# Routing of a two-layer mixture-of-experts step: the pick of a group and of two experts in another form, and one load of the memory tokens moved

## The chip, the cores and the metric

The kernel runs on one core of a Trainium2 chip. The metric is the time of the program on the device in microseconds (us). The core has a matrix engine (TensorE, PE in the rows; PEld is its load of weights), VectorE (DVE), ScalarE (ACT), GpSimd (POOL) and SyncE (SP). DMAs are issued by SP, ACT and POOL; in the rows SPq and ACTq are the issues of SP and ACT.

## The reference, cut to what matters

One inference step of a decoder trunk with two layers, for 512 prompt tokens and 8 sample tokens together, all in float32. Each layer is mixer, output projection, LayerNorm, mixture of experts, LayerNorm. The change is in the choice of the experts and in a load that the second layer's memory attention needs.

```
lg = xt @ w_group + b_group                      # 4 groups
g = argmax(lg);  p_g = softmax(lg)[g]
le_g = (xt @ w_router + b_router)[g]             # the 4 experts of that group
vals, idx = top_k(le_g, 2);  wk = softmax(vals) * p_g
y = sum over the 2 chosen experts of wk * expert(xt)      # 16 experts, SwiGLU, width 256
mem_k, mem_v = split(mem_prompt @ w_mem_kv[layer])        # 256 memory tokens
```

## The kernel before, in words

The 520 tokens lie as NT = 5 tiles of 128 partitions (the fifth holds the 8 sample tokens). The program is a row of blocks; all engines meet at the end of each block. The blocks that matter here come once for each layer l:

- `output_and_norm(l)`: output projection, residual and LayerNorm of the five tiles, their transposes into XT, and the 20 router logits of each token from XT. The semaphore `lgt_ready` reaches 2l + 2 when the last logits are computed. Meanwhile SP loads: LayerNorm rows (GB), w13 of experts 0 and 3, in layer 0 `MEMT1` (the transposed memory tokens, 1 MB), then w2 of the four experts that have fixed places. Once the last projection is done it loads, in layer 0, the two halves of the second layer's memory weights (`WM1`, 1 MB each), and w13 of experts 1 and 2 (2 MB each).
- `route(l, R)`: VectorE alone computes the choice, step by step. `link` puts a semaphore between one VectorE instruction and the next, so those run strictly one after another. From the logits `LG` (5 tiles x 20) it makes the one-hot choices `MS` (5 x 16, first, second, and their sum), then the running sums over tiles `OTH`. TensorE multiplies `OTH` and `MS` with constant matrices: the result in bank 4 is each expert's count (L1175), that in bank 3 each token's rank within its expert (L1176 and L1179). VectorE waits for the count (`rk_ready`), sorts the experts by it (`KEY`, L1262 on), and works out a row for each token and choice (`SLU`, L1292). With SLU, GpSimd scatters the tokens in ten indirect DMAs to `XS` (L1209). In layer 0, TensorE also makes the keys and values of the second layer's memory attention, in four pieces of eight products each (`memory(n)`, L1166): piece 0 ahead of the counts, pieces 1 to 3 behind the ranks; ScalarE copies them out and SP stores them.
- `experts(l)`: ScalarE waits until all ten scatters have landed (`xs_out`), then loads rows from XS (L1398); TensorE turns them and multiplies. SP issues the loads of the remaining experts' weights when the first rows have landed.

What the steps of the choice are before: one `pick` over all 100 logits at once, in fours, finds the largest of each four and its one-hot (five linked instructions of 100 elements); with it the group and the best expert of each group are known together. The best experts are then masked and a second `pick` of five instructions of 80 elements finds the second best of every group. Two products with the chosen group give MS. The exponentials and weights (`WT2`) are computed after SLU, while GpSimd issues its scatters. The count goes out on `rk_in` 2l + 1 ahead of the four running sums, which end in `rk_in` 2l + 2.

Of the kernel before, what the change touches and what calls it, by code (L numbers as in the profile page):

```python
# [76 lines left out]
def _constants():  # L77
# [19 lines left out]
    add("iota4", np.tile(np.arange(4)[None, :], (P, 5 * NT)))  # L97
# [33 lines left out]
def build(nc, I, O, stop=None):  # L131
    ctx = ExitStack()
    with ctx:
# [894 lines left out]
        MEMT1 = at("MEMT1", 114688, [P, KC, NMEM])  # L1028
        MKN1 = xt_flat[:, 3 * D:3 * D + 512].rearrange("p (t n) -> p t n", t=MT)

        def output_and_norm(l):

            with ExitStack() as st:
# [8 lines left out]
                with nc.Block() as block:  # L1042
                    @block.sync
                    def _(sp):
                        for c, name in enumerate(("ln_mix_g", "ln_mix_b")):
                            sp.dma_start(GB[:, c, :], I[name][l:l + 1, :].broadcast_to([P, D])).then_inc(ln_in, 16)
                        for e in (0, 3):
                            load_w13(sp, l, e, e)
                        if l == 0:
                            sp.dma_start(MEMT1[:, :, :], I["memT"]).then_inc(mem1_x, 16)  # L1050
                        for e in range(FIXED):
                            load_w2(sp, l, e, e)
                        sp.wait_ge(mm_ready, m0 + NT)
# [89 lines left out]
        def route(l, R):  # L1143

            LG, GHV, T4, O5, M5, O4, M4, MS, OTH, RK, SW2, SLU, WT2, OV, OVF, ELF, EL, SORT, OH, KEY, BC, EXP = (
                R[n] for n in ("LG", "GHV", "T4", "O5", "M5", "O4", "M4", "MS", "OTH", "RK", "SW2", "SLU", "WT2", "OV", "OVF", "ELF", "EL",
# [3 lines left out]
            with nc.Block() as block:  # L1152
# [9 lines left out]
                def _(pe):  # L1162
# [11 lines left out]
                    pe.wait_ge(rk_in, 2 * l + 1)  # L1174
# [3 lines left out]
                    pe.wait_ge(rk_in, 2 * l + 2)  # L1178
# [12 lines left out]
                def _(act):  # L1191
                    act.wait_ge(rt_exp, 2 * l + 1)
                    nc.scalar.activation(T4[:, 0, :, :], T4[:, 0, :, :], ACT.Exp).then_inc(rt_exp, 1)
# [19 lines left out]
                def _(dve):  # L1213
                    def link(ins):
                        dve_chain.link(dve, ins)
                    tt, ts, stt, red = nc.vector.tensor_tensor, nc.vector.tensor_scalar, nc.vector.scalar_tensor_tensor, nc.vector.tensor_reduce

                    def pick(out, x, m, tmp, first):

                        fours = lambda v: v.rearrange("p (g k) -> p g k", k=4)  # L1220
                        shape = [P, m.shape[1], 4]
                        link(red(m, fours(x), AX.X, ALU.max))
                        link(tt(fours(tmp), fours(x), m.unsqueeze(2).broadcast_to(shape), ALU.is_equal))
                        link(stt(tmp, tmp, -99.0, const("iota4")[:, 0:4 * m.shape[1]], ALU.mult, ALU.add))
                        link(red(first, fours(tmp), AX.X, ALU.min))
                        link(tt(fours(out), fours(tmp), first.unsqueeze(2).broadcast_to(shape), ALU.is_equal))

                    nc.vector.memset(OTH[:, 0, :], 0.0)
# [6 lines left out]

                    one, two, x4 = O5[:, 0, :], O4[:, 0, :], O4[:, 1, :]
                    top, low = M5[:, 0, :], M4[:, 0, :]
                    by_tile = lambda v: v.rearrange("p (t e) -> p t e", t=NT)
                    pick(one, LG[:, :, :].rearrange("p t e -> p (t e)"), top, O5[:, 1, :], M5[:, 1, :])
                    group = by_tile(one)[:, :, 0:4]  # L1240
                    tt(GHV[:, :, :], group, by_tile(const("valid"))[:, :, 0:4], ALU.mult)
                    link(stt(by_tile(x4), by_tile(one)[:, :, 4:20], -1e30, LG[:, :, 4:20], ALU.mult, ALU.add))
                    pick(two, x4, low, O4[:, 2, :], M4[:, 1, :])
                    for q, hot in enumerate((by_tile(one)[:, :, 4:20], by_tile(two))):
                        last = tt(MS[:, q, :, :].rearrange("p t (g k) -> p t g k", g=4), hot.rearrange("p t (g k) -> p t g k", g=4),
                                  GHV[:, :, :].unsqueeze(3).broadcast_to([P, NT, 4, 4]), ALU.mult)
                    link(last)
                    link(tt(MS[:, 2, :, :], MS[:, 0, :, :], MS[:, 1, :, :], ALU.add))
                    red(OTH[:, NT, :], MS[:, 2, :, :].rearrange("p t e -> p e t"), AX.X, ALU.add).then_inc(rk_in, 1)
                    for t in range(NT - 1):  # L1250
                        last = tt(OTH[:, t + 1, :], OTH[:, t, :], MS[:, 2, t, :], ALU.add)
                        if t < NT - 2:
# [40 lines left out]
                    dve.wait_ge(slot_ready, l + 1)  # L1293

                    tt(T4[:, 0, :, :], LG[:, :, 0:4], by_tile(top)[:, :, 0:1].broadcast_to([P, NT, 4]), ALU.subtract).then_inc(rt_exp, 1)
                    link(tt(T4[:, 1, :, :], by_tile(low), by_tile(top)[:, :, 1:5], ALU.subtract))
                    link(tt(T4[:, 1, :, :], T4[:, 1, :, :], group, ALU.mult))
                    red(SW2[:, 0, :], T4[:, 1, :, :], AX.X, ALU.add).then_inc(rt_done, 1)
# [9 lines left out]
                    dve.wait_ge(rt_exp, 2 * l + 2)  # L1308
                    link(red(SW2[:, 3, :], T4[:, 0, :, :], AX.X, ALU.add))
                    link(nc.vector.reciprocal(SW2[:, 3, :], SW2[:, 3, :]))  # L1310
                    dve.wait_ge(rt_done, 2 * l + 2)
                    link(ts(SW2[:, 1, :], SW2[:, 0, :], 1.0, None, ALU.add))
                    link(nc.vector.reciprocal(SW2[:, 1, :], SW2[:, 1, :]))
                    link(tt(WT2[:, 0, :], SW2[:, 1, :], SW2[:, 3, :], ALU.mult))
                    link(tt(WT2[:, 1, :], WT2[:, 0, :], SW2[:, 0, :], ALU.mult))
# [144 lines left out]
        def extra_tiles(l, R):  # L1460
# [54 lines left out]
            def on_act(act):  # L1515
# [14 lines left out]
                nc.scalar.activation(R["SW2"][0:1, 3, 0:1], R["SW2"][0:1, 3, 0:1], ACT.Copy).then_inc(y_all, 1)  # L1530
# [120 lines left out]
        def feed_forward(l):  # L1651
            here = [WRING * 24576 + 2048]

            def t(name, shape, dt=F32):
# [3 lines left out]
            R = dict(LG=t("LG", [P, NT, 20]), GHV=t("GHV", [P, NT, 4]), T4=t("T4", [P, 2, NT, 4]), O5=t("O5", [P, 2, NT * 20]), M5=t("M5", [P, 2, NT * 5]),  # L1658
                     O4=t("O4", [P, 3, NT * 16]), M4=t("M4", [P, 2, NT * 4]), MS=t("MS", [P, 3, NT, NE]), OTH=t("OTH", [P, NT + 1, NE]), RK=t("RK", [P, 2, NT, NE]),
# [1004 lines left out]
```

## Time and profile before

| | |
|---|---|
| median of 3 runs | 1322.12 us (1319.05 to 1322.39) |
| the profiled execution, its own time | 1322.12 us |
| its span, first to last instruction | 1320.3 us |
| TensorE busy | 1101.7 us, 83% of the span |
| VectorE busy | 395.9 us, 30% |
| mean granted TensorE clock | 0.912 of full |

A share of busy time says little of the stretch that the change touches: there TensorE and VectorE each wait for the other, and the stretch has to be read instruction by instruction.

### The profile page before, as it was taken

To read this page: it belongs to the slowest core of one execution; us is meant where nothing else is said; L and a number is where in the kernel's file an instruction comes from. 1 tells how busy PE (TensorE), PEld (TensorE's weight loads), DVE (VectorE), ACT (ScalarE), POOL (GpSimd) and SP (SyncE) were. 2 spreads that over 40 slices of the span, in tenths; PEclk is the share of its full clock that TensorE was granted. 3 is DMA by queue.
4 is the path that set the end of the run, shared out by engine and by line. 5 is a ranking of instruction groups with operands and counts; after the bars stand their busy time and mean duration, and the time that the engine had idled before them with its cause. 6 is when DMAs were issued, how large, how long until landed. Compare 5 with 4: busy or idle time off the path is not lost. (4 is left out here: it accounts for less than half of the span.)

```text
span 1320.3 us, 22081 instructions
## 1 busy us (share of the span) xinstructions
PE 1101.7 (83%) x8836; PEld 689.5 (52%) x8836; DVE 395.9 (30%) x1034; ACT 259.8 (20%) x686; POOL 57.7 (4%) x75
## 2 busy tenths in 40 slices
PE   7899999968994999917999888998876993699860
PEld 5688888854454333306887755554543442233210
DVE  2132223333534111136010023344333336011118
ACT  2122222113011111133110022223342101111014
POOL 4000000000002000030000000000000002000012
PEclk9999999979998899968999889999877997799885
DMA  9944442155626999999999955999623704899934
GB/s 335 407 151 120 120 120 81 45 172 227 272 103 246 343 400 410 339 337 319 356 351 351 340 178 186 351 358 353 251 106 119 287 0 186 312 374 374 420 127 187
DMA packets 131414, 333.91 MB, mean 253 GB/s; under 512 B 9951, under 2 KB 67472, under 8 KB 121710
## 3 DMA queue, kind: packets, MB, share of 16 engines
q1 hardware_dynamic: 115630, 274.98, 57.8%
q0 software_dynamic: 9200, 34.39, 6.6%
q10 hardware_dynamic: 6480, 23.10, 4.5%
q8 instruction: 71, 1.16, 0.3%
q14 instruction: 33, 0.27, 0.1%
HBM read 288.25 MB, written 44.19 MB: 252 GB/s over the span
## 5 line engine op out<-in xcount | busy, mean ns | idle before, releaser
L1359 PE MATMUL bank<-W,XT 128*32 128x512 f32 x1408 | 160.9, 610 | 6.3 <-DMA W<-in_w13f 3.9
L2141 PE MATMUL bank<-XT,W 128*128 128x260 f32 x448 | 113.1, 409 | 4.7 <-DVE CAT L2399 3.2
L1071 PE MATMUL bank<-WOUT,CAT 128*128 128x512 f32 x256 | 111.6, 594 | 0.0
L2141 PEld LDWEIGHTS bank<-XT,W 128*128 128x128 f32 x448 | 88.5, 203 | 27.6 <-issue 8.2
L1359 PEld LDWEIGHTS bank<-W,XT 128*32 128x32 f32 x1408 | 44.9, 113 | 106.8 <-issue 103.2
L485 PE MATMUL bank<-XT,WH 128*128 128x260 f32 x448 | 100.0, 384 | 0.0
L485 PEld LDWEIGHTS bank<-XT,WH 128*128 128x128 f32 x448 | 84.5, 190 | 13.3
L485 PE MATMUL bank<-WH,XT 128*128 128x256 f32 x384 | 84.0, 379 | 0.0
L1381 PE MATMUL bank<-WD,GT 128*32 128x512 f32 x704 | 80.0, 595 | 1.6 <-DVE GT L1455 1.6
L1071 PEld LDWEIGHTS bank<-WOUT,CAT 128*128 128x128 f32 x256 | 48.0, 190 | 57.9 <-issue 57.8
L485 PEld LDWEIGHTS bank<-WH,XT 128*128 128x128 f32 x384 | 72.5, 190 | 10.0 <-issue 0.4
L1348 PE MATMUL bank<-C,CAT 128*128 128x128 f32 x176 | 25.8, 293 | 42.0 <-DMA CAT<-XS 42.0
L1447 DVE TENSOR_TENSOR XT<-bank,XT 128x256 f32<-128x256 f32 x22 | 9.3, 424 | 161.0 <-ACT XT L1422 161.0
L1992 PE MATMUL bank<-PGS,QD 128*32 128x128 f32 x1536 | 48.6, 279 | 6.1 <-DMA PGS<-in_KP 6.1
L1348 PEld LDWEIGHTS bank<-C,CAT 128*128 128x128 f32 x176 | 20.3, 148 | 59.2 <-DMA CAT<-XS 42.5
L2081 PE MATMUL bank<-PGS,CAT 128*32 128x384 f32 x512 | 47.3, 491 | 4.2 <-DMA PGS<-in_VP 4.2
L1992 PEld LDWEIGHTS bank<-PGS,QD 128*32 128x32 f32 x1536 | 41.5, 112 | 14.1 <-issue 12.6
L2141 PE MATMUL bank<-WV,XT 128*128 128x256 f32 x192 | 45.8, 394 | 1.7 <-ACT XT L987 1.7
L1381 PEld LDWEIGHTS bank<-WD,GT 128*32 128x32 f32 x704 | 20.8, 109 | 45.7 <-issue 43.7
L1209 POOL DMA_INDIRECT XS<-X,SLU x20 | 19.0, 949 | 524.8 <-DVE SLU L1292 519.3
L2141 PEld LDWEIGHTS bank<-WV,XT 128*128 128x128 f32 x192 | 36.8, 196 | 8.0 <-ACT XT L987 1.8
L1422 ACT ACTIVATE XT<-bank 128x256 f32<-128x256 f32 x22 | 8.5, 385 | 157.9 <-PE bank L1359 157.9
(401 smaller groups left out, 1275.5 us busy)
## 6 DMA issues: line engine op xcount, KB each, us to landing
W<-in_w13f SPq DMA_DIRECT2D x32, 2048.0 KB, 12.7
PGS<-in_KP SPq DMA_DIRECT2D x128, 384.0 KB, 5.2
PGS<-in_VP SPq DMA_DIRECT2D x128, 384.0 KB, 5.2
WD<-in_w2f SPq DMA_DIRECT2D x32, 1024.0 KB, 13.6
WH<-in_w_a SPq DMA_DIRECT2D x13, 1024.0 KB, 11.1
CAT<-XS ACTq DMA_DIRECT2D x22, 512.0 KB, 10.0
XS<-CAT POOLq DMA_DIRECT2D x19, 512.0 KB, 15.5
WOUT<-in_w_out SPq DMA_DIRECT2D x4, 2048.0 KB, 13.1
```

Of the source, the lines that this page charges most:

```text
L485: last = nc.tensor.matmul(PB[u["bank"]][:, 0:u["w"]], u["lhsT"](w, k), u["rhs"](w, k), start=(k == 0), stop=(k == KC - 1))
L1071: last = nc.tensor.matmul(PB[2 * (i % 2) + c][:, :], CAT[:, k, t * P:(t + 1) * P], w_out(c)[:, k, :], start=(k == 0), stop=(k == KC - 1))
L1209: nc.gpsimd.indirect_dma_start(XS, bass.IndirectOffsetOnAxis(ap=SLU[0:rows(t), q, t:t + 1], axis=0), X[0:rows(t), t, :], None).then_inc(xs ...
L1348: last = nc.tensor.transpose(PB[k // 4][:, (k % 4) * P:(k % 4 + 1) * P], XG[:, g % 3, k * P:(k + 1) * P], ident)
L1359: last = nc.tensor.matmul(PB[2 + g % 2][32 * j:32 * j + 32, :], XGT[:, g % 2, k, 32 * j:32 * j + 32], W13[:, LANES[l][g][j] % WRING, k, :] ...
L1381: last = nc.tensor.matmul(PB[5 + c][32 * j:32 * j + 32, :], GT[:, g % 2, k, 32 * j:32 * j + 32], WD2[:, LANES[l][g][j] % WRING, k, c * 512 ...
L1422: nc.scalar.activation(SIL[:, g % 2, :], PB[2 + g % 2][:, 0:FE], ACT.Silu).then_inc(s_ready, 1)
L1447: nc.vector.tensor_tensor(GA[:, g % 2, :], PB[2 + g % 2][:, FE:2 * FE], SIL[:, g % 2, :], ALU.mult).then_inc(g_ready, 1)
L1992: last = nc.tensor.matmul(bank[32 * j:32 * j + 32, q * P:(q + 1) * P], QD[:, i, 4 * g + j, :], page[:, j, i, :], start=(i == 0), stop=(i = ...
L2081: last = nc.tensor.matmul(PB[6 + c][32 * j:32 * j + 32, 0:384], weight, v, start=(p == 0), stop=(p == PAGES))
L2141: last = nc.tensor.matmul(PB[u["bank"]][0:u["m"], 0:u["w"]], u["lhsT"](w, k), u["rhs"](w, k), start=(k == 0), stop=(k == KC - 1))
```

## The change

1. **The choice.** The group is picked first (five linked instructions on 5 x 4 elements), its exponential is computed on ScalarE and VectorE waits for it, the four logits of the chosen group are gathered by a product and a strided sum, and then the best and the second best of these four are picked (five instructions each on 5 x 4 elements). MS is made with four linked products in place of two unlinked ones. The first running sum starts from a zeroed row as before, but there are now five sums in a chain, the last of which is the count; the separate sum for the count (L1249) goes, and one `rk_in` stands for both.
2. **The weights WT2** are computed before the wait for the count instead of behind SLU.
3. **MEMT1** gets its place in XT instead of a place of its own, and so its load is issued at the end of SP's part in `output_and_norm(0)`, after a wait for the last logits, behind the loads of WM1 and of w13 of experts 1 and 2.
4. The constant `iota4` shrinks from 100 to 20 columns, and a scratch column is another one.

```
-        MEMT1 = at("MEMT1", 114688, [P, KC, NMEM])
+        MEMT1 = xt_flat[:, 0:2048].rearrange("p (k n) -> p k n", k=KC)
...
                         for e in (0, 3):
                             load_w13(sp, l, e, e)
-                        if l == 0:
-                            sp.dma_start(MEMT1[:, :, :], I["memT"]).then_inc(mem1_x, 16)
...
                         for e in (1, 2):
                             load_w13(sp, l, e, e)
+                        if l == 0:
+                            sp.wait_ge(lgt_ready, 2)
+                            sp.dma_start(MEMT1, I["memT"]).then_inc(mem1_x, 16)
...
-                    pe.wait_ge(rk_in, 2 * l + 1)
+                    pe.wait_ge(rk_in, l + 1)
                     nc.tensor.matmul(PB[4][:, 0:NE], const("ones"), OTH[:, NT, :], start=True, stop=True).then_inc(rk_ready, 1)
                     nc.tensor.matmul(PB[3][:, 0:NT * NE], const("before"), MS[:, 2, :, :].rearrange("p t e -> p (t e)"),
                                      start=True, stop=False)
-                    pe.wait_ge(rk_in, 2 * l + 2)
...
+                    def pick(out, x, m, tmp):
+
+                        link(red(m, x, AX.X, ALU.max))
+                        link(tt(tmp, x, m.unsqueeze(2).broadcast_to(four), ALU.is_equal))
+                        link(stt(tmp, tmp, -99.0, iota, ALU.mult, ALU.add))
+                        link(red(SW2[:, 5, :], tmp, AX.X, ALU.min))
+                        link(tt(out, tmp, SW2[:, 5, :].unsqueeze(2).broadcast_to(four), ALU.is_equal))
...
+                    pick(GH[:, :, :], LG[:, :, 0:4], SW2[:, 4, :], T4[:, :, 1, :])
+                    tt(T4[:, :, 0, :], LG[:, :, 0:4], SW2[:, 4, :].unsqueeze(2).broadcast_to(four), ALU.subtract).then_inc(rt_exp, 1)
+                    dve.wait_ge(rt_exp, 2 * l + 2)
+                    link(red(SW2[:, 3, :], T4[:, :, 0, :], AX.X, ALU.add))
+                    link(nc.vector.reciprocal(SW2[:, 3, :], SW2[:, 3, :]))
+                    link(tt(T4[:, :, :, :], LG[:, :, 4:20].rearrange("p t (g k) -> p t g k", g=4),
+                            GH[:, :, :].unsqueeze(3).broadcast_to([P, NT, 4, 4]), ALU.mult))
+                    link(red(LEG[:, 0, :, :], T4[:, :, :, :].rearrange("p t g k -> p t k g"), AX.X, ALU.add))
+                    pick(HK[:, 0, :, :], LEG[:, 0, :, :], SW2[:, 1, :], LEG[:, 2, :, :])
+                    link(stt(LEG[:, 1, :, :], HK[:, 0, :, :], -1e30, LEG[:, 0, :, :], ALU.mult, ALU.add))
+                    pick(HK[:, 1, :, :], LEG[:, 1, :, :], SW2[:, 2, :], LEG[:, 2, :, :])
+                    tt(SW2[:, 0, :], SW2[:, 2, :], SW2[:, 1, :], ALU.subtract).then_inc(rt_done, 1)
+                    for q in range(2):
+                        link(tt(MS[:, q, :, :].rearrange("p t (g k) -> p t g k", g=4), GH[:, :, :].unsqueeze(3).broadcast_to([P, NT, 4, 4]),
+                                HK[:, q, :, :].unsqueeze(2).broadcast_to([P, NT, 4, 4]), ALU.mult))
+                        link(tt(MS[:, q, :, :], MS[:, q, :, :], const("valid").rearrange("p (t e) -> p t e", t=NT), ALU.mult))
                     link(tt(MS[:, 2, :, :], MS[:, 0, :, :], MS[:, 1, :, :], ALU.add))
-                    red(OTH[:, NT, :], MS[:, 2, :, :].rearrange("p t e -> p e t"), AX.X, ALU.add).then_inc(rk_in, 1)
-                    for t in range(NT - 1):
+                    link(nc.vector.memset(OTH[:, 0, :], 0.0))
+                    for t in range(NT):
                         last = tt(OTH[:, t + 1, :], OTH[:, t, :], MS[:, 2, t, :], ALU.add)
...
                     last.then_inc(rk_in, 1)
+                    dve.wait_ge(rt_done, 2 * l + 2)
+                    link(ts(SW2[:, 1, :], SW2[:, 0, :], 1.0, None, ALU.add))
+                    link(nc.vector.reciprocal(SW2[:, 1, :], SW2[:, 1, :]))
+                    link(tt(WT2[:, 0, :], SW2[:, 1, :], SW2[:, 3, :], ALU.mult))
+                    tt(WT2[:, 1, :], WT2[:, 0, :], SW2[:, 0, :], ALU.mult)
                     dve.wait_ge(rk_ready, 2 * l + 1)
...
```

## Rows read from the trace of the kernel before

**Rows 1.** The page: the span, and output projection's group (busy, mean, idle before).

```profile
span 1320.3 us, 22081 instructions
...
L1071 PE MATMUL bank<-WOUT,CAT 128*128 128x512 f32 x256 | 111.6, 594 | 0.0
```

**Rows 2.** Timeline, layer 0: start us, us, engine, line, what [idle before].

```profile
396.24 0.23 PE L1090 MATMUL bank<-C,LT 20*128 20x20 f32 x1 [0.36 <-ACT LT L1117]
...
396.97 3.69 PE L1166 MATMUL bank<-CAT,MEMT 128*128 128x256 f32 x16 [0.50 <-PEq L1042]
...
397.68 0.26 DVE L1222 TENSOR_REDUCE M<-LG 128x25 f32<-128x100 f32 x1
...
401.59 0.29 DVE L1249 TENSOR_REDUCE OTH<-MS 128x16 f32<-128x80 f32 x1
401.79 0.80 DVE L1251 TENSOR_TENSOR OTH<-OTH,MS 128x16 f32<-128x16 f32 x4
...
401.93 0.40 PE L1175 MATMUL bank<-OTH,C 128*128 128x16 f32 x2 [1.27 <-DVE OTH L1249]
...
402.50 0.16 DVE L1262 SCALAR_TENSOR_TENSOR KEY<-bank,C 128x12 f32<-128x12 f32 x1
...
408.58 0.17 DVE L1292 CAST SLU<-SW 128x10 uint32<-128x10 f32 x1
...
420.35 0.95 POOL L1209 DMA_INDIRECT XS<-X,SLU  x1 [0.30 <-issue]
426.88 1.31 ACTq L1398 DMA_DIRECT2D CAT<-XS  x3
```

**Rows 3.** Timeline, the same places in layer 1.

```profile
1101.72 0.26 DVE L1222 TENSOR_REDUCE M<-LG 128x25 f32<-128x100 f32 x1
...
1105.98 0.61 PE L1175 MATMUL bank<-OTH,C 128*128 128x16 f32 x2 [5.46 <-DVE OTH L1249]
...
1106.62 0.17 DVE L1262 SCALAR_TENSOR_TENSOR KEY<-bank,C 128x12 f32<-128x12 f32 x1
```

**Rows 4.** Timeline, layer 0: what small steps of the choice take.

```profile
399.79 0.24 DVE L1223 TENSOR_TENSOR O<-O,M 128x80 f32<-128x80 f32 x1
...
408.79 0.18 DVE L1295 TENSOR_TENSOR T<-LG,M 128x20 f32<-128x20 f32 x1
...
409.00 0.22 ACT L1193 ACTIVATE T<-T 128x20 f32<-128x20 f32 x1 [10.96 <-DVE T L1295]
...
412.17 0.28 DVE L1312 TENSOR_SCALAR SW<-SW 128x5 f32<-128x5 f32 x1
412.48 0.19 DVE L1313 RECIPROCAL SW<-SW 128x5 f32<-128x5 f32 x1
```

**Rows 5.** SP's issues (start, us), and issues by size with us to landing.

```profile
325.38 0.43 SPq L1020 DMA_DIRECT2D W<-in_w13f  x1
325.85 0.57 SPq L1050 DMA_DIRECT2D MEMT<-in_memT  x1
...
W<-in_w13f SPq DMA_DIRECT2D x1, 2048.0 KB, 15.4
...
DMA to landing us min/median/max: 6.7/12.0/17.4
...
388.65 0.45 SPq L1020 DMA_DIRECT2D W<-in_w13f  x1
...
W<-in_w13f SPq DMA_DIRECT2D x1, 2048.0 KB, 16.8
```

**Rows 6.** Windows: us, busy PE, PEld, DVE, ACT, POOL, clock, DMA, GB/s; a timeline row.

```profile
1104.00:1105.00 1.00, 0.00 (x0) 0.00 (x0) 0.86 (x5) 0.00 (x0) 0.00 (x0) 0.86 0.00 0
...
430.09 1.97 PE L1348 MATMUL bank<-C,CAT 128*128 128x128 f32 x8 [16.16 <-DMA CAT<-XS]
...
435.00:436.00 1.00, 1.00 (x12) 0.21 (x8) 0.00 (x0) 0.00 (x0) 0.00 (x0) 0.65 0.87 344
```

**Rows 7.** Waits between 300 and 360 us: who waited for whom, total, times, longest.

```profile
DVE X L1135 <- DMA GBM<-in_ln_mix_b: 6.7, 1, 6.7
```

More of the change, by code:

```diff
@@ L96, in _constants @@
     add("map2", (row >= H) * 1.0)
-    add("iota4", np.tile(np.arange(4)[None, :], (P, 5 * NT)))
+    add("iota4", np.tile(np.arange(4)[None, :], (P, NT)))
     add("past", np.tile(OVR * np.arange(7)[None, :], (P, 1)))
@@ L1143, in route @@
         def route(l, R):
-            LG, GHV, T4, O5, M5, O4, M4, MS, OTH, RK, SW2, SLU, WT2, OV, OVF, ELF, EL, SORT, OH, KEY, BC, EXP = (
-                R[n] for n in ("LG", "GHV", "T4", "O5", "M5", "O4", "M4", "MS", "OTH", "RK", "SW2", "SLU", "WT2", "OV", "OVF", "ELF", "EL",
+            LG, GH, T4, LEG, HK, MS, OTH, RK, SW2, SLU, WT2, OV, OVF, ELF, EL, SORT, OH, KEY, BC, EXP = (
+                R[n] for n in ("LG", "GH", "T4", "LEG", "HK", "MS", "OTH", "RK", "SW2", "SLU", "WT2", "OV", "OVF", "ELF", "EL",
                                "SORT", "OH", "KEY", "BC", "EXP"))
@@ L1192, in _ @@
                     act.wait_ge(rt_exp, 2 * l + 1)
-                    nc.scalar.activation(T4[:, 0, :, :], T4[:, 0, :, :], ACT.Exp).then_inc(rt_exp, 1)
+                    nc.scalar.activation(T4[:, :, 0, :], T4[:, :, 0, :], ACT.Exp).then_inc(rt_exp, 1)
                     act.wait_ge(rt_done, 2 * l + 1)
@@ L1216, in _ @@
                     tt, ts, stt, red = nc.vector.tensor_tensor, nc.vector.tensor_scalar, nc.vector.scalar_tensor_tensor, nc.vector.tensor_reduce
[L1218 to L1228, printed above, removed]
+                    iota = const("iota4").rearrange("p (t k) -> p t k", t=NT)
+                    four = [P, NT, 4]
+                    def pick(out, x, m, tmp):
[4 more added lines that the diff above has]
+                        link(tt(out, tmp, SW2[:, 5, :].unsqueeze(2).broadcast_to(four), ALU.is_equal))
                     nc.vector.tensor_copy(BC[:, :, 0:FIXED], places[:, :, 0:FIXED])
@@ L1234, in _ @@
                     link(last)
[L1236 to L1247, printed above, removed]
+                    pick(GH[:, :, :], LG[:, :, 0:4], SW2[:, 4, :], T4[:, :, 1, :])
@@ L1248, in _ @@
                     link(tt(MS[:, 2, :, :], MS[:, 0, :, :], MS[:, 1, :, :], ALU.add))
-                    red(OTH[:, NT, :], MS[:, 2, :, :].rearrange("p t e -> p e t"), AX.X, ALU.add).then_inc(rk_in, 1)
-                    for t in range(NT - 1):
+                    link(nc.vector.memset(OTH[:, 0, :], 0.0))
+                    for t in range(NT):
                         last = tt(OTH[:, t + 1, :], OTH[:, t, :], MS[:, 2, t, :], ALU.add)
-                        if t < NT - 2:
+                        if t < NT - 1:
@@ L1292, in _ @@
                     nc.vector.tensor_copy(SLU[:, :, :], SW2[:, 0:2, :]).then_inc(slot_ready, 1)
[L1293 to L1298, printed above, removed]
                     link(tt(SORT[:, 0, :, :], OH[:, :, :].rearrange("p e q -> p q e"), const("iotaov")[:, FIXED:NE].unsqueeze(1).broadcast_to(square), ALU.mult))
@@ L1307, in _ @@
                     link(nc.vector.tensor_copy(EL[:, :], ELF[:, 0:OVER]))
[L1308 to L1315, printed above, removed]
         def experts(l, R):
@@ L1529, in on_act @@
                 tiles(act, count, done, body)
-                nc.scalar.activation(R["SW2"][0:1, 3, 0:1], R["SW2"][0:1, 3, 0:1], ACT.Copy).then_inc(y_all, 1)
+                nc.scalar.activation(R["SW2"][0:1, 5, 0:1], R["SW2"][0:1, 5, 0:1], ACT.Copy).then_inc(y_all, 1)
             def on_dve(dve):
@@ L1657, in t @@
                 return at(f"{name}_{l}", where, shape, dt)
-            R = dict(LG=t("LG", [P, NT, 20]), GHV=t("GHV", [P, NT, 4]), T4=t("T4", [P, 2, NT, 4]), O5=t("O5", [P, 2, NT * 20]), M5=t("M5", [P, 2, NT * 5]),
-                     O4=t("O4", [P, 3, NT * 16]), M4=t("M4", [P, 2, NT * 4]), MS=t("MS", [P, 3, NT, NE]), OTH=t("OTH", [P, NT + 1, NE]), RK=t("RK", [P, 2, NT, NE]),
+            R = dict(LG=t("LG", [P, NT, 20]), GH=t("GH", [P, NT, 4]), T4=t("T4", [P, NT, 4, 4]), LEG=t("LEG", [P, 3, NT, 4]),
+                     HK=t("HK", [P, 2, NT, 4]), MS=t("MS", [P, 3, NT, NE]), OTH=t("OTH", [P, NT + 1, NE]), RK=t("RK", [P, 2, NT, NE]),
                      SW2=t("SW2", [P, 6, NT]),
```

## The prediction

> **What bounds the kernel now.** I read the page first. TensorE is busy 83% of the time, and its large groups, such as the output projection, stand with no idle time before them [rows 1]. So the change can matter only where TensorE has little to do, and that is the routing block, once in each layer. There I read the timeline, instruction by instruction, over 396 to 432 us in layer 0 and over 1100 to 1136 us in layer 1.
>
> The reader is to see one chain in layer 0 [rows 2]. VectorE starts its first maximum at 397.68. It hands over the count at 401.88 (401.59 + 0.29), and TensorE multiplies it from 401.93 for 0.40. VectorE starts the sort (KEY) at 402.50, as its four running sums end, and works without a break until SLU at 408.58. GpSimd then issues its ten scatters, the last at 420.35 for 0.95, and ScalarE can load the first rows of the experts at 426.88. Nothing of the experts' work starts before that, not even the loads of their further weights, which SP holds back until the first rows have landed. So whatever moves KEY moves all that follows, by the same amount. Layer 1 repeats this [rows 3]: first maximum 1101.72, count on TensorE 1105.98 for 0.61, KEY 1106.62, which here follows the end of the count (1106.59) by 0.03. From first maximum to KEY it is 4.82 us in layer 0 and 4.90 in layer 1. What I need is this distance after the change, and whether TensorE can take the count when VectorE has it.
>
> **The choice, on VectorE.** Prices [rows 4]: a linked instruction of 80 elements is 0.24 + 0.03 to the next = 0.27. The 0.03 is the gap between 412.17 + 0.28 and 412.48. One of 20 or fewer elements is 0.18 + 0.03 = 0.21, a reciprocal 0.19 + 0.03 = 0.22, a scalar add 0.28 + 0.03 = 0.31. Five times fewer elements thus make an instruction only a fifth cheaper: the number of links counts, not the elements. An instruction that isn't linked lets the next begin before it ends; I take some 0.10, half of the 0.18, as an estimate. From the first maximum on, the new order is:
>
> - pick of the group, 5 x 0.21 = 1.05
> - exponential on ScalarE, waited for: ScalarE starts 0.21 after the subtraction does (409.00 - 408.79) and takes 0.22, then 0.03 back as above: 0.46
> - sum and reciprocal, 0.21 + 0.22 = 0.43
> - gather: product of 80, 0.27, and a strided sum, which I price by the strided one there is, 0.29 + 0.03 = 0.32 [rows 2]: 0.59
> - pick, mask, pick: 11 x 0.21 = 2.31; a difference, not linked, 0.10
> - four linked products of 80, 4 x 0.27 = 1.08, and their sum, 0.27
> - zeroing a row, 0.10, and five running sums at 0.80/4 = 0.20 each [rows 2], 1.00
>
> That is 7.39 us up to the end of the last sum. In layer 1 TensorE then needs 0.05 to start and 0.61 for the count, to 8.05, plus 0.03. Meanwhile VectorE does the four instructions of WT2: 0.31 + 0.22 + 0.20 + 0.10 = 0.83, to 8.22. So WT2 hides the count's way to TensorE and back, and itself costs only the last 0.14. KEY stands at 8.22 in place of 4.90: **+3.3 us in layer 1**. What follows KEY is the same in number and shape. The ranks are ready some 1 us after the count, and are needed 3.9 us after KEY, so the merged `rk_in` costs nothing. The WT2 work that used to stand behind SLU ran under GpSimd's issues; taking it from there gives nothing back. The unlinked zeroing of OTH at the block's start gives back at most 0.07. The table of the exponential is loaded at the block's start, and that load ends about 0.7 us before the exponential is asked for. Bounds: 2.8 if strided and doubly broadcast operands are as cheap as plain ones and the wait for ScalarE is shorter, 4.0 if each of the links that I priced at 0.21 costs 0.02 more and the broadcast products cost as the strided sum.
>
> In layer 0 the same arithmetic gives 8.22 against 4.82, so +3.4 if TensorE were free. It won't be.
>
> **The load of MEMT1.** TensorE executes in order, and in layer 0 it has `memory(0)` ahead of the count. Before, MEMT1 had landed long ago, and `memory(0)` ran from 396.97 for 3.69, ending 1.3 us before the count came [rows 2]. Now the load is issued after the last logits, shortly before 396.2, and stands in SP's queue behind 2 x 1 MB of WM1 and 2 x 2 MB of w13. The last of these was issued at 388.65 and landed 16.8 later, at 405.4 [rows 5]. The price of a MEMT1 right behind a w13 is on record, as the kernel before has just this pair: w13 issued at 325.38 landed after 15.4, at 340.8, MEMT1 issued at 325.85 after 17.4 (the longest in the landing row), at 343.25 [rows 5]. The difference is 2.45 us. So MEMT1 lands at 405.4 + 2.45 = 407.9, when VectorE has had the count ready since 397.68 + 7.39 = 405.1.
>
> Then `memory(0)` comes, and not at full clock. TensorE ended its last product at 396.47 and would be idle for 11.4 us. In layer 1 it idled from 1100.51 and the granted clock fell from 2.4 to 1.2 GHz late in the microsecond 1104 to 1105 [rows 6]; the count there took 0.61 against 0.40. It came back 5.6 us after work began (430.09 to about 435.7, from the 0.65 in that row) [rows 6]. So the first 5.6 us do 2.8 us of the 3.69, and 0.9 is left: 6.5 us, ending at 414.4. The count then takes 0.40 and 0.03, and KEY stands at 414.85 in place of 402.50: **+12.35 us in layer 0**. The choice's 3.4 are hidden in this. The bounds: if the clock stays full, 3.69 and KEY at 412.05, +9.55; if all of `memory(0)` runs at half, 7.4, the count too, and it lands 1 us later, +14.5.
>
> Queued behind `memory(0)` on TensorE are the count, the ranks, and `memory(1)` to `memory(3)`; for the last wait ScalarE's copies and SP's stores. They move by the same 12 us, as GpSimd's scatters do, and stay beside them. SP's wait and issue at the end of `output_and_norm(0)` take about 0.6 and end close to where the block ended, so VectorE starts at most 0.1 late, which the wait for MEMT1 hides; even 2 us there would be hidden. The early place in the queue that MEMT1 leaves empties w2 loads 2.4 us sooner, and these are not waited for. 40 KB less of constants at the start: at most 0.1 us.
>
> Sum: 12.35 + 3.3 = 15.65 us. The profiled execution took 1322.12 us, of which the span is 1320.3 and 1.8 lie around it; it equals the median shown. So 1322.1 + 15.7 = **1337.8 us**. The likeliest case's own range is 1334.5 (clock full in layer 0, low bound of the choice) to 1341.0.
>
> **Rivals.**
>
> *The load doesn't queue.* If MEMT1 goes past the w13 loads, it lands at 396.0 + 6.7, as when the queue has nothing ahead of it; the nearest row is the first load of the memory tokens, 6.7 us to landing [rows 5]: 402.7. The clock has fallen by then, `memory(0)` ends at 409.2, KEY stands at 409.6, +7.1, in all +10.4: 1332.5 us. Against it speaks that landings of SP's loads came in the order of issue in the rows I have. The Trainium skill (DMA: Bandwidth & Descriptors, Anatomy of one DMA) fits a transfer as 2.0 us plus its bytes over 436 GB/s; that makes an estimate of 4.4 us here and a landing near 400.4, and by it `memory(0)` would be done before the count comes, for +6.7 in all. The row of 6.7 us for a load of this size speaks against so early a landing, and the same page (Queues, rings and completion order) says that descriptors are consumed in ring order on each DMA engine, which the pair 340.8 and 343.25 agrees with.
>
> *The load is hidden.* If `memory(0)` is over by 405.1, whatever the reason, for which MEMT1 would have to land by about 401, only the choice is left: 3.4 + 3.3 = +6.7, 1328.8 us. For it speaks nothing but that the DMA engines were not all equally loaded near the end of w13.
>
> *The load starts only when the others have landed.* If the queue is so full that MEMT1 can't run behind the w13 without a gap, its price is not 2.45 but that of a load by itself, 6.7 [rows 5]: it lands at 405.4 + 6.7 = 412.1, `memory(0)` ends at 418.6, KEY stands at 419.05, +16.55, in all +19.9 and 1342 us. Every microsecond by which MEMT1 is late counts in full from 405.1 - 6.5 = 398.6 on, so this decides at once. Against it speaks the pair 340.8 and 343.25, which had no gap.
>
> *The other side.* Without MEMT1 in its queue at 325.85, the LayerNorm rows, for which VectorE waited 6.7 us [rows 7], might land sooner if transfers in flight share the bandwidth. At most that is the share of 1 MB, 2.4 us, and it would have to bring more than 15.65 to decide. TensorE's projection beside it has no idle time [rows 1], so it brings nothing. Only if both this and a wrong reading of the chain held would the kernel not be slower.
>
> **How the numbers follow.** Forecast 0.70, load doesn't queue 0.12, hidden 0.07, load by itself 0.06, other side 0.05. The time is that of the forecast, 1337.8. The range takes in the two cheaper cases, from 1328.5, and reaches to the upper bound of the forecast, 1341. 0.3% of this time is 4 us, about what a measurement can tell from no change; all cases but the last lie beyond it: slower 0.95, within 0.03, faster 0.02.
>
> **What would show it.** In the changed kernel's timeline: from VectorE's first maximum to KEY, 8.2 us in layer 1, and in layer 0 17.2, with `memory(0)` starting near 408 after a wait for the DMA of MEMT1, and a granted clock of half when it starts. VectorE should stand idle from about 8.2 us after the first maximum in layer 0 until KEY. From KEY to the first load of rows it should be 24.4 us in layer 0 as before. I am wrong if `memory(0)` starts before 402, if it runs at full clock, or if the distance in layer 1 is below 7.5 or above 9.

## The result: 1.6% slower, and the profile after

The changed kernel takes 1342.62 us (median of 4 runs, 1331.12 to 1344.34) against 1321.55 for the kernel before on the same chip; the ratio is 1.016, 95% interval 1.0128 to 1.0192. The forecast was 1337.8, with a range that ended at 1341.0: the direction and the mechanism were as forecast, the time lies above the range. All means below leave out slow executions, over 1.5% above the fastest of their batch: three of the kernel before (1336.8, 2339 and 4083 us), one of e12 (1333.2) and one of the changed kernel (1351.3). Over the whole study the kernel before then has a mean of 1323.5 us (137 executions, standard deviation 4.3) and the changed one 1342.3 (34 executions, 4.0): **+18.8 us**, with a standard error of 0.8.

The page of the changed kernel, the lines that answer to [rows 1]:

```profile
span 1340.8 us, 22089 instructions
...
L1072 PE MATMUL bank<-WOUT,CAT 128*128 128x512 f32 x256 | 111.6, 594 | 0.0
```

Its timeline in layer 0, which answers to [rows 2]:

```profile
397.52 0.33 SPq L1059 DMA_DIRECT2D XT<-in_memT  x1
...
397.85 0.23 PE L1091 MATMUL bank<-C,LT 20*128 20x20 f32 x1 [0.36 <-ACT LT L1118]
...
398.40 0.17 DVE L1228 COPY BC<-C 128x8 f32<-128x8 f32 x1 [5.93 <-PEq L1042]
...
399.25 0.17 DVE L1222 TENSOR_REDUCE SW<-LG 128x5 f32<-128x20 f32 x1
...
401.48 0.29 DVE L1241 TENSOR_REDUCE LEG<-T 128x20 f32<-128x80 f32 x1
...
405.73 1.01 DVE L1253 TENSOR_TENSOR OTH<-OTH,MS 128x16 f32<-128x16 f32 x5
...
409.56 5.95 PE L1167 MATMUL bank<-CAT,XT 128*128 128x256 f32 x16 [11.48 <-DMA XT<-in_memT]
...
415.35 0.29 PE L1176 MATMUL bank<-OTH,C 128*128 128x16 f32 x2
...
415.68 0.17 DVE L1269 SCALAR_TENSOR_TENSOR KEY<-bank,C 128x12 f32<-128x12 f32 x1 [8.24 <-PE bank L1176]
...
433.51 0.95 POOL L1209 DMA_INDIRECT XS<-X,SLU  x1 [0.30 <-issue]
439.98 1.31 ACTq L1391 DMA_DIRECT2D CAT<-XS  x3
```

VectorE has the count at 406.74 and then, but for WT2, stands idle until 415.68. TensorE idles for 11.48 us for MEMT1, and then needs 5.95 us for `memory(0)`, which took 3.69 before. From the first maximum to KEY it is 16.43 us, 4.82 before; from KEY to the first load of rows 24.30, 24.38 before. In layer 1, answering to [rows 3]:

```profile
1120.14 0.17 DVE L1228 COPY BC<-C 128x8 f32<-128x8 f32 x1 [5.93 <-PEq L1042]
...
1120.99 0.17 DVE L1222 TENSOR_REDUCE SW<-LG 128x5 f32<-128x20 f32 x1
...
1128.53 0.61 PE L1176 MATMUL bank<-OTH,C 128*128 128x16 f32 x2 [8.71 <-DVE OTH L1253]
...
1129.17 0.17 DVE L1269 SCALAR_TENSOR_TENSOR KEY<-bank,C 128x12 f32<-128x12 f32 x1
```

There it is 8.18 us against 4.90, +3.28, and VectorE still works on WT2 when TensorE begins the count. The loads, answering to [rows 5]: the second w13 was issued at 390.27, MEMT1 at 397.52.

```profile
W<-in_w13f SPq DMA_DIRECT2D x1, 2048.0 KB, 16.7
...
XT<-in_memT SPq DMA_DIRECT2D x1, 1024.0 KB, 11.9
```

The first row is the second w13, the second MEMT1. They landed at 407.0 and 409.4, 2.4 us apart. Then windows in `memory(0)`, with the columns of [rows 6]:

```profile
409.50:410.50 1.00, 0.94 (x2) 0.84 (x3) 0.00 (x0) 0.00 (x0) 0.00 (x0) 0.50 0.00 0
...
413.50:414.50 1.00, 1.00 (x5) 0.82 (x4) 0.00 (x0) 0.00 (x0) 0.00 (x0) 0.68 0.00 0
414.50:415.50 1.00, 1.00 (x8) 0.90 (x6) 0.00 (x0) 0.00 (x0) 0.00 (x0) 1.00 0.00 0
```

TensorE begins at half clock and has the full one back at about 414.1, after 4.6 us of work.

I measure every kernel below by how much later its KEYs come in the block: from VectorE's first instruction there (the copy to BC) to KEY. In the kernel before that first instruction is

```profile
396.82 0.17 DVE L1229 COPY BC<-C 128x8 f32<-128x8 f32 x1 [5.96 <-PEq L1042]
...
1100.87 0.17 DVE L1229 COPY BC<-C 128x8 f32<-128x8 f32 x1 [5.97 <-PEq L1042]
```

so KEY comes after 5.68 us in layer 0 and 5.75 in layer 1 before, and after 17.28 and 9.03 in the changed kernel. Both together give **+14.9 us**. The measured time is more: 3.9 us more by the means, 6.2 by the medians of the four runs. That remainder is what the later experiments are about.

### The profile page after: what moved, and what is told of

It is laid out like the page before. It is cut to its first block and busy times, and to the rows that moved or that the text cites. A ratio compares the mean times of both kernels' runs of the same rounds, so it can differ in the third digit from the quotient of the medians.

```text
span 1340.8 us, 22089 instructions
## 1 busy us (share of the span) xinstructions
PE 1109.1 (83%) x8836; PEld 693.1 (52%) x8836; DVE 397.2 (30%) x1046; ACT 259.8 (19%) x686; POOL 56.6 (4%) x75
## 5 line engine op out<-in xcount | busy, mean ns | idle before, releaser
L2134 PE MATMUL bank<-XT,W 128*128 128x260 f32 x448 | 118.7, 424 | 4.7 <-DVE CAT L2392 3.2
L2134 PEld LDWEIGHTS bank<-XT,W 128*128 128x128 f32 x448 | 92.2, 211 | 28.9 <-issue 7.7
L485 PEld LDWEIGHTS bank<-XT,WH 128*128 128x128 f32 x448 | 84.5, 190 | 13.3
L1985 PEld LDWEIGHTS bank<-PGS,QD 128*32 128x32 f32 x1536 | 40.4, 110 | 16.7 <-issue 11.9
## 6 DMA issues: line engine op xcount, KB each, us to landing
WH<-in_w_a SPq DMA_DIRECT2D x13, 1024.0 KB, 11.9
```

Source lines behind the costliest of these rows:

```text
L485: last = nc.tensor.matmul(PB[u["bank"]][:, 0:u["w"]], u["lhsT"](w, k), u["rhs"](w, k), start=(k == 0), stop=(k == KC - 1))
L1985: last = nc.tensor.matmul(bank[32 * j:32 * j + 32, q * P:(q + 1) * P], QD[:, i, 4 * g + j, :], page[:, j, i, :], start=(i == 0), stop=(i = ...
L2134: last = nc.tensor.matmul(PB[u["bank"]][0:u["m"], 0:u["w"]], u["lhsT"](w, k), u["rhs"](w, k), start=(k == 0), stop=(k == KC - 1))
```

## The experiments

Times are means in us against the mean of the kernel before on the same chip in the same hour; the error is one standard error. "Path" is the delay of KEY, from the block's start, in both layers together, read from the kernel's own trace; in e7 it holds 0.8 for a block that starts later. "Rest" is the difference less the path. The last column is the ratio on record with its 95% interval.

| kernel | mean, difference | path | rest | ratio, 95% |
|---|---|---|---|---|
| e1_load | 1336.5, +14.7 ± 1.6 | +11.5 | +3.2 | 1.0117 (1.0085 to 1.0149) |
| e2_choice | 1335.9, +14.1 ± 2.3 | +6.7 | +7.4 | 1.0108 (1.0069 to 1.0147) |
| e3_behind | 1334.4, +12.6 ± 2.1 | +6.6 | +6.0 | 1.0094 (1.0058 to 1.0130) |
| e4_wide | 1337.1, +15.3 ± 2.1 | +15.0 | +0.3 | 1.0118 (1.0081 to 1.0155) |
| e5_delay0 | 1343.4, +21.1 ± 1.7 | +16.5 | +4.6 | 1.0155 (1.0121 to 1.0190) |
| e8_delay1 | 1343.4, +21.1 ± 2.1 | +16.4 | +4.7 | 1.0162 (1.0123 to 1.0202) |
| e6_warm | 1337.0, +14.7 ± 1.3 | +12.5 | +2.2 | 1.0114 (1.0082 to 1.0147) |
| e7_front | 1335.6, +13.3 ± 2.0 | +7.8 | +5.5 | 1.0105 (1.0067 to 1.0143) |
| e9_same | 1323.9, -0.1 ± 1.9 | 0 | -0.1 | 0.9995 (0.9965 to 1.0025) |
| e10b_hidden1 | 1324.7, +0.9 ± 1.2 | 0 | +0.9 | 0.9997 (0.9978 to 1.0016) |
| e11_hidden0 | 1323.2, -0.6 ± 1.5 | 0 | -0.6 | 0.9989 (0.9963 to 1.0015) |
| e12_shift | 1321.9, -1.9 ± 1.5 | 0 | -1.9 | 0.9981 (0.9952 to 1.0010) |
| e13_after | 1342.7, +19.0 ± 2.5 | +14.6 | +4.4 | 1.0149 (1.0106 to 1.0191) |
| e14_short0 | 1332.1, +8.4 ± 1.8 | +4.3 | +4.1 | 1.0053 (1.0022 to 1.0085) |
| e15_both | 1341.9, +18.2 ± 2.0 | +15.0 | +3.2 | 1.0136 (1.0091 to 1.0180) |
| e16_warm_experts | 1325.1, +2.3 ± 1.7 | 0 | +2.3 | 1.0024 (0.9998 to 1.0050) |
| e17_warm_route | 1325.6, +1.6 ± 1.7 | 0 | +1.6 | 1.0012 (0.9982 to 1.0041) |
| e18_warm_longer | 1325.0, -0.2 ± 1.7 | 0 | -0.2 | 0.9994 (0.9962 to 1.0026) |

### One part at a time

**e1_load**, the kernel before with MEMT1 and its load alone moved (point 3 of the change).

> The kernel before with only MEMT1 moved: its place in XT, its load issued after the last logits, behind WM1 and w13 of experts 1 and 2; the choice as before. In the changed kernel's profile KEY in layer 0 came 11.6 us later, measured from the first maximum, and waited for memory(0). Theory 'two chains' (the whole cost is the later KEY in the two routing blocks): KEY in layer 0 about 11.6 us later than before, layer 1 as before, some 1333.1 us against 1321.5. Theory 'downstream' (a later start of what follows also costs TensorE clock further on, some 5 us): 1338. Rival 'not the load' (VectorE's own longer choice sets KEY): no change, 1321.5.

KEY came 17.15 us after the block's start in layer 0, +11.5, and in layer 1 at 5.76 as before:

```profile
391.72 0.17 DVE L1230 COPY BC<-C 128x8 f32<-128x8 f32 x1 [5.96 <-PEq L1042]
...
403.00 5.71 PE L1167 MATMUL bank<-CAT,XT 128*128 128x256 f32 x16 [11.63 <-DMA XT<-in_memT]
...
408.87 0.17 DVE L1263 SCALAR_TENSOR_TENSOR KEY<-bank,C 128x12 f32<-128x12 f32 x1 [11.39 <-PE bank L1176]
```

The load alone makes all of layer 0's delay, although here the choice is the short one: VectorE waits 11.39 us for the count behind it.

**e2_choice**, the changed kernel with MEMT1 in its old place and loaded early.

> The changed kernel with MEMT1 put back to its own place and loaded early, so only the choice, the WT2 work and iota4 are changed. Theory 'two chains': KEY 3.4 us later in layer 0 and 3.3 in layer 1, +6.7, 1328.2 us; memory(0) again right at the block's start. 'Downstream': more than that by up to 5 us, about 1333. Rival 'not the choice' (another engine covers it): 1321.5.

KEY at 9.04 in both layers, +3.4 and +3.3, and `memory(0)` again 3.69 us at the start of the block. The path is as expected; the time is 7.4 us over it, with an error of 2.3.

**e3_behind**, the changed kernel with this on TensorE:

```
-                        memory(0)          # and its two waits, ahead of the count
...
-                        for n in range(1, 4):
+                        for n in range(4): # behind the ranks, the waits ahead of it
```

> The changed kernel with memory(0) and its waits for MEMT1 moved behind the counts and ranks on TensorE. Nothing that VectorE waits for is behind the load any more. 'Two chains': KEY in layer 0 some 8.2 us after the first maximum, as in layer 1, so +6.7; the four pieces then start when MEMT1 lands, near 409.6, take some 16.5 us, and the stores of the keys and values end near 433, 1 to 3 us later than the block could close, so 1329 to 1331 us. If the wait for MEMT1 isn't what holds the count, 1342 as the changed kernel.

```profile
396.73 0.17 DVE L1226 COPY BC<-C 128x8 f32<-128x8 f32 x1 [5.93 <-PEq L1042]
...
405.76 0.17 DVE L1267 SCALAR_TENSOR_TENSOR KEY<-bank,C 128x12 f32<-128x12 f32 x1
...
408.08 15.87 PE L1167 MATMUL bank<-CAT,XT 128*128 128x256 f32 x64 [1.39 <-DMA XT<-in_memT]
```

KEY comes 9.03 us after the block's start in layer 0, although MEMT1 lands as late as in the changed kernel. So a late load alone doesn't hold VectorE: it does so through the order on TensorE, where the products that need it stand ahead of the count. The four pieces took 15.87 us from 408.08, and the first load of rows came only 0.2 us later after KEY than before, not the 1 to 3 us expected for the stores.

**e7_front**, the changed kernel with the load of MEMT1, and its wait, ahead of the two w13 loads.

> The changed kernel with the load of MEMT1, and its wait for the last logits, ahead of the loads of w13 of experts 1 and 2 in SP's queue. Theory 'queue' (the load is late because 4 MB lie ahead of it): it lands about 4.5 to 6.7 us after its issue, near 402 to 404, and with the clock fallen or just falling memory(0) ends at 406 to 409 against 407 when VectorE has the count: KEY 9 to 11 us after the block's start in place of 17.3, so 6 to 8 us faster than the changed kernel. The w13 of experts 1 and 2 land near 412, well before the first rows at 432. Rival 'the load is slow by itself': KEY stays at 17.

```profile
397.73 0.34 SPq L1057 DMA_DIRECT2D XT<-in_memT  x1
...
398.11 0.91 SPq L1020 DMA_DIRECT2D W<-in_w13f  x2
...
XT<-in_memT SPq DMA_DIRECT2D x1, 1024.0 KB, 4.8
...
402.68 6.00 PE L1167 MATMUL bank<-CAT,XT 128*128 128x256 f32 x16 [4.39 <-DMA XT<-in_memT]
```

The same load lands 4.8 us after its issue in place of 11.9: 7.1 us of its lateness were the queue, as forecast. 4.8 is well below the 6.7 that I took as the price of an empty queue. The fit of the Trainium skill (DMA: Bandwidth & Descriptors, Anatomy of one DMA), 2.0 us plus bytes over 436 GB/s, gives an estimate of 4.4 us; the page made it for transfers issued by GpSimd, and this one, issued by SP, is 0.4 us above it. The block starts 0.8 us late, since SP's two w13 issues now stand ahead of its end. KEY comes at 9.39.

**e6_warm**, the changed kernel with TensorE kept at work:

```
                         pe.wait_ge(mem1_w, 32)
+                        for _ in range(23):
+                            nc.tensor.matmul(PB[7][:, 0:256], ident, C[:, 0:256], start=True, stop=True)
                         pe.wait_ge(mem1_x, 16)
```

> The changed kernel, with 23 products of 256 columns on TensorE (identity by constants, into a bank that is free) while it would wait for MEMT1, 10.6 us of work that nobody reads. The load lands as before; memory(0) then runs at full clock, 3.7 us in place of the 5.95 seen. Theory 'cold clock is a term of its own': KEY in layer 0 2.2 us earlier than in the changed kernel, 15.0 after the block's first instruction of VectorE in place of 17.3. Rival: memory(0) took long for another reason (its operands in XT, the landing in pieces), then no gain.

```profile
390.30 10.17 PE L1174 MATMUL bank<-C 128*128 128x256 f32 x46 [0.32 <-PEq L1042]
...
401.32 3.72 PE L1167 MATMUL bank<-CAT,XT 128*128 128x256 f32 x16 [0.85 <-DMA XT<-in_memT]
```

`memory(0)` takes 3.72 us again and KEY comes at 14.90, 2.4 earlier than in the changed kernel. Half clock was a term of its own, worth 2.2 us. Against the kernel before, e6 costs 14.7 ± 1.3 and the changed kernel 18.8 ± 0.8: the time falls by 4.1 ± 1.5, which agrees with the 2.4 but doesn't measure it well.

### The part that the two KEYs don't explain

**e4_wide**: `iota4` with 100 columns as before, so that no tile moves.

> The changed kernel with iota4 as wide as before (100 columns), so that every tile behind the constants lies at the address that it had before and the load of constants is as long. 'Two chains' and 'downstream': as the changed kernel, 1342. Rival 'layout' (the 5 us that the two KEYs don't explain come from the shifted addresses or from the constants): 1336 to 1337.

1337.1 with a path of +15.0; alone this looked like the layout. Two kernels below speak against it: e12 moves the tiles and costs nothing, and e15 has the old layout and a rest of 3.2 all the same. The changed kernel's +18.8 lies 3.5 ± 2.2 above e4, which is within two errors.

**e5_delay0** and **e8_delay1**: the kernel before with

```
+                    if l == 0:                                  # l == 1 in e8
+                        for _ in range(116):
+                            link(nc.vector.memset(OVF[:, 0:16], 0.0))
```

> The kernel before with 116 linked memsets of 16 elements on VectorE ahead of the first pick in layer 0: a pure delay of KEY by 116 x 0.10 = 11.6 us, the size that the changed kernel showed there, with nothing else changed. Theory 'two chains': +11.6 us, 1332.8 against 1321.2. Theory 'downstream' (what follows in layer 0's experts and the second layer's projections loses TensorE clock when it starts later, as the traces of all changed kernels so far have the stretch from the combination to the store of the keys 2 to 6 us longer): +15 to +18, 1336 to 1339.

> The same 116 memsets in layer 1 in place of layer 0, where behind the delay only the experts, the combination and the end are left. Both theories: +11.6, 1332.8; if here too some 5 us more appear, the excess belongs to no stretch between the two routings, and any change of timing or of the program costs it.

A linked memset took 0.142 us, not 0.10, so the delay was 16.5 us. Both kernels cost 21.1 ± 2: 4.6 more than the delay, even where only the last experts and the last combination lie behind it.

**e9_same**, a second look at the kernel before.

> The kernel before, unchanged but for a comment: a second set of times and a second profile of the same program. So far every kernel that differs from it took some 2 to 10 us more than its later KEYs, even with the delay behind the stretch that came out longer. Theory 'placement' (the program before happens to lie well, and each other build less well): same as before, 1321, and the stretch from the combination to the store of the keys again near 394 us. Rival 'luck of one profile' (the stretch varies between executions of one program as much as between programs): the stretch anywhere from 394 to 401, at a median still of 1321. Rival 'order of measuring' (it is being the other kernel that costs): 1326 to 1328.

The stretch from the combination's first gather to the store of the keys, in the kernel before, in e9 and in the changed kernel (columns as in [rows 6]):

```profile
572.99:967.29 394.30, 336.74 (x3569) 240.57 (x3569) 117.09 (x327) 93.85 (x296) 10.44 (x10) 0.91 0.85 303
```

```profile
574.54:976.81 402.27, 343.76 (x3569) 244.41 (x3569) 117.22 (x327) 93.84 (x296) 9.32 (x10) 0.90 0.84 297
```

```profile
587.96:987.14 399.18, 341.35 (x3569) 242.29 (x3569) 117.27 (x327) 93.72 (x296) 9.30 (x10) 0.90 0.84 299
```

The same instructions of one program take 394.30 us in one execution and 402.27 in another. The 4.9 us by which this stretch is longer in the changed kernel's trace say nothing of the change; in e15 below, which has delays as long as the changed kernel's, it is the shortest of all that were looked at, 391.93 us. "Luck of one profile" holds; "order of measuring" falls, as e9 costs nothing.

This stretch is not the only one that varies. The loads for the first `output_and_norm` are issued between 317.3 and 325.9 us in the twenty kept traces, ahead of everything that the change or an experiment touches but the width of the constants. And the spread goes with TensorE's clock: over 133 executions of the kernel before, the 40 with a mean granted clock of 0.907 of full or less took 1327.5 us on average, the 35 with 0.912 or more 1319.7. Which of the two brings the other is not shown; e17 and e18 below raise the mean to 0.920 by work in idle time and gain nothing.

**e10b_hidden1**, **e11_hidden0** (30 such memsets behind WT2, beside the scatters, in layer 1 and in layer 0) and **e12_shift** (80 unused columns among the constants). A first form of e10b, with 60 memsets that weren't linked, gave no result.

> The kernel before with 30 linked memsets on VectorE at the end of the routing in layer 1, 30 x 0.142 = 4.3 us that lie beside GpSimd's scatters, so nothing waits for them and KEY stays where it was. All executions of the kernel before so far have a mean of 1323.0 us (55 times, standard deviation 4.2). Theory 'spread' (the times of one program vary by that much, and what kernels took beyond their later KEYs is chance): mean within 3 us of the kernel before of the same job. Theory 'placement' (any other build costs some 4 us): 1326 to 1328.

> The same 30 memsets at the end of the routing in layer 0, hidden under the scatters too. 'Spread': within 3 us of the kernel before. 'Placement': some 4 us more.

> The kernel before with 80 unused columns added to the constants, which moves every tile behind them by 320 bytes in each partition, as the changed kernel's shorter iota4 did the other way; no instruction is added or removed. 'Spread': within 3 us of the kernel before. 'Placement' by the addresses of the tiles: some 4 us more.

None costs anything beyond its error: +0.9, -0.6, -1.9 (± 1.2 to 1.5). "Placement", which asked for some 4 us more, falls, and with it the layout.

**e13_after** (the changed kernel again), **e14_short0** (30 memsets ahead of the first pick in layer 0), **e15_both** (82 in layer 0, 23 in layer 1).

> The changed kernel again but for a comment, beside a dozen executions or more of the kernel before on the same chip. The later KEYs in its profile make +14.9 us. 'Two chains': +15, to within 2. 'Excess' (a stretch off the two routings is longer on average too): +18 to +21. In the traces the stretch from the combination to the store of the keys will be between 394 and 402 us.

> The kernel before with 30 linked memsets of 16 elements on VectorE ahead of the first pick in layer 0, 30 x 0.142 = 4.3 us of delay: the same instructions that cost nothing behind SLU. 'Two chains': +4.3. 'Excess' as a fixed price of starting the experts at another time: +8. 'Excess' in proportion to the delay (20 to 30% of it): +5.3.

> The kernel before with 82 linked memsets ahead of the first pick in layer 0 and 23 in layer 1, 11.6 and 3.3 us: the delays of the changed kernel with none of its edits, memory(0) early as before. 'Two chains': +14.9. 'Excess' from the delays alone: as the changed kernel in this job, +18 to +21. If this is +15 and the changed kernel +19, the excess belongs to the edits, in some place other than KEY.

```profile
396.75 0.17 DVE L1229 COPY BC<-C 128x8 f32<-128x8 f32 x1 [5.96 <-PEq L1042]
...
414.11 0.17 DVE L1264 SCALAR_TENSOR_TENSOR KEY<-bank,C 128x12 f32<-128x12 f32 x1
```

e15 has none of the edits, only the delays (KEY 17.37 us after the block's start in layer 0 and 9.01 in layer 1), and costs what the changed kernel costs beside it: +18.2 ± 2.0 and +19.0 ± 2.5, a difference between them of 0.8 ± 2.8. So the change's cost is, within that error, the cost of its delays.

Whether a delay costs more than its length is not settled kernel by kernel, since most rests are within two or three errors of zero. But all eleven kernels with a later KEY have a positive rest (0.3 to 7.4, mean 4.1), and the seven with KEY in place have -1.9 to +2.3, mean 0.3. Kernels of one batch share their executions of the kernel before, so the eleven are not independent; the changed kernel over the whole study, 18.8 ± 0.8 for a path of 14.9, says the same. The rest did not grow with the delay (4.1 at 4.3 us, 4.6 at 16.5). Where it lies is open: outside the stretches from block start to KEY, the twelve kept traces with a later KEY are 0.9 ± 2.3 us longer on average than the eight with KEY in place, which neither shows the rest nor excludes it.

### Does a cold start of the experts cost time?

**e16_warm_experts**: the kernel before, with ten products as in e6 ahead of the experts' first transposes, so that TensorE would be at full clock when the first rows land.

> The kernel before with ten products of 256 columns, whose result nobody reads, on TensorE ahead of the first transposes of experts in each layer. TensorE is free there from the end of the block of the routing (about 421.5 and 1125.5 us) until the first rows land (430.1 and 1133.4), and starts at half clock, for 5.6 and 5.4 us. Ten products take about 5.6 us at half clock and 1.8 at full, so they end near 429 and 1133. Theory 'cold clock is a term of its own': the experts start at full clock and end 2.8 and 2.7 us sooner, 5.5 us in all, against the kernel before. Rival: the experts of both layers are bound by the loads of their weights, which start when they did, and the gain is waited away: no change.

```profile
420.51 5.96 PE L1387 MATMUL bank<-C 128*128 128x256 f32 x20 [12.95 <-PEq L1152]
...
426.31 1.04 PE L1348 MATMUL bank<-C,CAT 128*128 128x128 f32 x8
...
428.13 7.07 PE L1359 MATMUL bank<-W,XT 128*32 128x512 f32 x64 [0.78 <-DVE XT L1436]
```

The products began with the block, at 420.51, just as the first rows were asked for (420.48), and ended after they could have landed: in the kernel before the rows came 3.2 us after they were asked for, here TensorE was free for them only 5.8 us after. The full clock came (7.07 us in place of 8.47 for the first w13 products) and had been paid for ahead, so this is inconclusive.

**e17_warm_route** and **e18_warm_longer** have the products at the end of the block before: 27 in layer 0 and 41 in layer 1, then 29 and 46.

> In the run before this one the ten products began only when the block of the routing ended, together with the load of the first rows, so they ran at half clock themselves and held TensorE 2.6 us beyond the landing: the first w13 product ended 14.7 us after the load's issue, 14.4 before. Here the kernel before has 27 products of 256 columns in layer 0 and 41 in layer 1 at the end of TensorE's part of the routing block, ahead of that block's end, so TensorE works up to about 426.4 and 1129.2 and is idle for under 4.5 us. Theory 'cold clock is a term of its own': the experts' first transposes take 1.0 in place of 2.0 us, their first w13 product 7.1 in place of 8.5, 2.3 to 2.8 us less in each layer, about 5 in all, mean near 1318 beside 1323. Rival: the experts are bound by their weights, and the gain is waited away: no change.

> As the run before, with 29 and 46 products in place of 27 and 41. There a product took 0.44 us, not the 0.46 that I had reckoned with, so they ended 4.6 and 5.8 us before the rows landed, and the granted clock had fallen when the experts began. Here they end some 3.7 us before. Theory 'cold clock is a term of its own': first transposes 1.0 us, first w13 product 7.1, 2.3 us less in each layer, mean 4 to 5 below the kernel before. Rival 'bound by weights': no change although the experts start at full clock. If the clock has fallen again, nothing is told.

In both the clock had fallen when the rows landed: after 4.55 and 5.83 us of idle time in e17 and after 3.71 and 3.61 in e18. The first w13 products still took 8.89 and 8.52 us in e17, 8.72 and 8.54 in e18. No time changed and the question stays open; nothing here beats the kernel before.

## Why the prediction was wrong, point by point

- **Where the change acts**: right. The chain from the first maximum over KEY and SLU to the first rows is what lengthened. From KEY to the first load of rows it is the same to 0.1 us in layer 0 and 0.2 longer in layer 1 (23.55 for 23.34).
- **The choice in layer 1**: +3.3 forecast, +3.28 seen. The strided sum took 0.29 (401.48), as priced, and the count was hidden under WT2.
- **The load of MEMT1**: right. It landed 2.4 us behind the w13 ahead of it (2.45 forecast), and `memory(0)` began 10.31 us after the first maximum (10.2 forecast). e7 shows that it was the queue.
- **`memory(0)` at half clock**: right in kind, its size 0.55 off: 6.5 us forecast, 5.95 seen, since the clock came back after 4.6 us of work (4.1 in e1, 4.7 in e7) and not the 5.6 read from the experts' start. The count took 0.29 for 0.40 and began 0.16 before the modelled end of `memory(0)`; `memory(0)` began 0.1 later than forecast. Together this makes the layer 0 term 11.6 for 12.35.
- **The rivals**: the load queued, and was not hidden. "Starts only when the others have landed" would have put it 6.7 us behind the last w13, and it came 2.4 behind; that this rival's 1342 us is the time that was measured is chance. The other side didn't come: `output_and_norm(0)`, from SP's first issue to the start of the routing, takes 73.04 us in the changed kernel and 73.07 in the kernel before. None of the signs of being wrong that the prediction lists was seen.
- **The steps that failed** are in "How the numbers follow" and in the sentence that whatever moves KEY moves all that follows by the same amount. First, the sum was set on one execution of 1322.1 and three runs within 3.3 us; the 137 executions lie between 1313.6 and 1333.3 with a mean of 1323.5, 1.4 more. My upper end of 1341.0 held the bounds of the terms (14.5 and 4.0, which make 1340.6) and nothing for that spread. Second, and larger, I put at nothing whatever a delay costs beyond its length, and the measured cost is above the sum of the delays: 18.8 ± 0.8 for 14.9 in the changed kernel, +18.2 ± 2.0 for 15.0 in e15, and by 4.1 on average over the eleven kernels. From the forecast, 1337.8 - 0.8 (terms too high) + 1.4 + 3.9 = 1342.3, the mean of the 34 executions. The 3.9 is what is left of the measured difference, not the result of a reading, and its mechanism is open; that the edits have no part in it, beyond the delay, is shown by e15 within its error.

## What to carry to other kernels

Where one engine executes in order, look at what stands ahead of a small result on which another engine waits: here one load at the end of a full queue held eight products, these held the count, and the count held KEY for 11.6 us, while moving the products behind the count (e3) took that wait off VectorE's path (KEY 9.03 us after the block's start in place of 17.28). On small tiles count the linked instructions, not the elements: from one start to the next it was 0.21 us for 20 elements and 0.27 for 80. And before a range is given, ask how far executions of the same program lie apart: differences of one trace against another in stretches that the change doesn't touch, here 394 to 402 us for one program, are no part of its effect.

## What the runs showed of the hardware that was not expected

- A stretch of TensorE work beside page loads near 300 GB/s took 394.30 us in one execution and 402.27 in another of the same program, with TensorE busy for 336.74 and 343.76.
- TensorE's granted clock was back at 2.4 GHz between 2.9 us (e16) and 4.7 us (e7) after a start at 1.2 GHz in products of 256 columns without gaps, and 5.6 us after the experts' start in the kernel before. After the last product it fell to 1.2 GHz as early as 1.7 us later (e3, 396.40 to 398.11) and as late as 4.7 us later (kernel before, 413.93 to 418.63). So one row of one trace doesn't give either time.
- Executions of one program differ in their mean granted clock, 0.901 to 0.918, and those with 0.907 or less took 7.8 us longer than those with 0.912 or more.
- A linked memset of 16 elements on VectorE took 0.142 us from one to the next.
- A 1 MB load issued behind two 1 MB loads that had landed took 4.8 us to landing (e7). Issued behind two 2 MB loads that were still on their way, it took 11.9 us (the changed kernel).
